# The late weight stream: both DMA queues share every set instead of taking sets in turn

### Which function is being tuned?

```python
def reference(x, c, w_ada, ...):                       # x (1, 512, 2048), c (1, 2048)
    mod = silu(c) @ w_ada + b_ada                      # six parts: shift, scale, gate, twice
    h = rms_norm(x, norm1_w) * (1 + scale1) + shift1
    proj = h @ w_in                                    # q, k, v of two branches, forget logits, two gates
    y_a = sliding_window_attention(...) @ w_o_swa      # 8 query heads, 2 key/value heads, sinks, rotary
    y_f = forgetting_attention(...) @ w_o_fox          # 8 heads, causal, cumulative log-decay bias
    merged = sigmoid(g_a) * y_a + sigmoid(g_f) * y_f
    x = x + gate1 * (merged @ w_out)
    h2 = rms_norm(x, norm2_w) * (1 + scale2) + shift2
    g, u = split(h2 @ w_ffn_in, 2)                     # 2048 x 2 * 5632
    return x + gate2 * ((silu(g) * u) @ w_ffn_out)     # 5632 x 2048
```

### What was edited?

From unit 196 to unit 307 every set of 4 units is loaded by two transfers of 2 MB: SyncE loads partitions 0 to 63 and GpSimd partitions 64 to 127. TensorE waits for both before it uses a unit of the set. The bytes, the slots, the order of the sets and what each load waits for stay. The pairs before and the last 20 units are as they were.

```diff
-def soft(n, size):
-    return size == IN_ROW and (n - SWITCH) // IN_ROW % 2 == 1
...
+SET_SLOTS = sorted({slot for n, size, slot, before in TRANSFERS if size == IN_ROW})
+SET_COUNT = {n + e: (slot, len([m for m, other, at, held in TRANSFERS if other == IN_ROW and at == slot and m <= n]))
+             for n, size, slot, before in TRANSFERS if size == IN_ROW for e in range(size)}
...
         def _(sp):
             for m, (n, size, slot, before) in enumerate(TRANSFERS):
-                if soft(n, size):
-                    continue
...
-                    sp.dma_start(slots(slot, size), stream_in[:, o:o + size * UNIT]).then_inc(raw_landed[slot], 16)
+                    mine = P // 2 if size == IN_ROW else P
+                    sp.dma_start(slots(slot, size)[0:mine], stream_in[0:mine, o:o + size * UNIT]).then_inc(raw_landed[slot], 16)
...
             pool.wait_ge(p_out, PAIRS)
             for n, size, slot, before in TRANSFERS:
-                if soft(n, size):
+                if size == IN_ROW:
                     for used, j in [UNITS[u] for u in before]:
                         pool.wait_ge(unit_done, j + 1)
                     o = n * UNIT
-                    g.dma_start(slots(slot, size), stream_in[:, o:o + size * UNIT]).then_inc(soft_landed[slot], 16)
+                    g.dma_start(slots(slot, size)[P // 2:P], stream_in[P // 2:P, o:o + size * UNIT]).then_inc(
+                        other_landed[slot], 16)
...
             def landed(n):
-                (slot, by_pool), count = LANDING[n]
-                pe.wait_ge(soft_landed[slot] if by_pool else raw_landed[slot], 16 * count)
+                sem_, count = LANDING[n]
+                pe.wait_ge(raw_landed[sem_], 16 * count)
+                if n in SET_COUNT:
+                    slot, sets = SET_COUNT[n]
+                    pe.wait_ge(other_landed[slot], 16 * sets)
```

More of the change, by code:

```diff
@@ L125, in ring @@
         wait_for.append((n, size, slot, [holder[slot + e] for e in range(size) if slot + e in holder]))
-        counted = (slot, soft(n, size))
-        landings[counted] = landings.get(counted, 0) + 1
+        landings[slot] = landings.get(slot, 0) + 1
         for e in range(size):
@@ L130, in ring @@
             slots.append(slot + e)
-            uses[n + e] = (counted, landings[counted])
+            uses[n + e] = (slot, landings[slot])
         n += size
@@ L171 @@
 RAW_SLOT, LANDING, TRANSFERS = ring(len(UNITS))
-SOFT_SLOTS = sorted({slot for n, size, slot, before in TRANSFERS if soft(n, size)})
+SET_SLOTS = sorted({slot for n, size, slot, before in TRANSFERS if size == IN_ROW})
+SET_COUNT = {n + e: (slot, len([m for m, other, at, held in TRANSFERS if other == IN_ROW and at == slot and m <= n]))
+             for n, size, slot, before in TRANSFERS if size == IN_ROW for e in range(size)}
 LAST_G = f"fo{OG - 1}"
@@ L321, in build @@
         raw_landed = [sem(f"raw_landed{i}") for i in range(RAW_RING + MORE_RAW)]
-        soft_landed = {slot: sem(f"soft_landed{slot}") for slot in SOFT_SLOTS}
+        other_landed = {slot: sem(f"other_landed{slot}") for slot in SET_SLOTS}
         out_landed = sem("out_landed")
@@ L1081, in ada @@
                 n, macs = AT["a", a], AK * (a - A_HEAD)
-                (slot, by_pool), count = LANDING[n]
-                dve.wait_ge(raw_landed[slot], 16 * count)
+                sem_, count = LANDING[n]
+                dve.wait_ge(raw_landed[sem_], 16 * count)
                 if s == 0 and i >= 6:
```

### What did one profiled run look like?

How to read it: one execution, slowest core, us unless ns; L and a number is a source line. 1 busy time by engine, 2 the same in 40 slices (tenths; PEclk the granted TensorE clock), 3 DMA queues, 4 the chain that set the end, 5 groups by cost and what they waited for, 6 DMA issues and landing times.

```text
span 1033.0 us, 11807 instructions; the slowest of 8 cores (1028.9 to 1033.0 us)
## 1 busy us (share of the span) xinstructions
PE 867.7 (84%) x4694; PEld 471.2 (46%) x4694; DVE 218.1 (21%) x277; ACT 103.3 (10%) x244; POOL 21.1 (2%) x37
## 2 busy tenths in 40 slices
PE   3769989999998779999999956587777777777998
PEld 1123334444444334456566534354444444444555
DVE  0220034872863775002101101000000000000000
ACT  1301023004101000110212100000000000000000
POOL 0000000000000000021000000000000000000000
PEclk9968978888889988888889979698777777777888
DMA  8999999999999999999999999999999999999997
GB/s 280 343 342 343 334 344 342 344 348 343 337 346 345 342 348 342 347 337 344 343 341 345 344 341 348 333 336 345 341 343 347 345 343 344 348 344 343 343 343 239
DMA packets 22164, 349.99 MB, mean 339 GB/s; under 512 B 2464, under 2 KB 3488, under 8 KB 4064
## 3 DMA queue, kind: packets, MB, share of 16 engines
q1 hardware_dynamic: 19728, 290.24, 81.7%
q0 software_dynamic: 2016, 58.72, 16.5%
q10 hardware_dynamic: 368, 0.28, 0.1%
HBM read 348.71 MB, written 0.52 MB: 338 GB/s over the span
## 4 chain that ended last, share of the span: by engine, by line
PE 50%; DMA 45%; another core or an unknown queue 2%; ACT 1%; issue 1%; SPq 0%; DVE 0%; ACTq 0%; DVEq 0%; POOLq 0%
DMA first_raw<-stream 41%; PE bank L671 22%; PE bank L541 21%; DMA more_raw<-stream 4%; PE bank L518 2%; PE bank L836 1%; PE bank L817 0%; ACT hid L876 0%; PE bank L819 0%; PE bank L818 0%; PE bank L526 0%; PE bank L495 0%; PE bank L708 0%; PE bank L713 0%
## 5 line engine op out<-in xcount | busy, mean ns | idle before, releaser
L541 PE MATMUL bank<-first_raw,hid 128*128 128x512 f32 x544 | 283.2, 684 | 20.4 <-DMA first_raw<-stream 15.2
L671 PE MATMUL bank<-first_raw,st_h 128*64 128x256 f32 x1792 | 248.7, 444 | 52.0 <-DMA first_raw<-stream 51.9
L671 PEld LDWEIGHTS bank<-first_raw,st_h 128*64 128x64 f32 x1792 | 152.8, 160 | 142.5 <-issue 79.2
L541 PEld LDWEIGHTS bank<-first_raw,hid 128*128 128x128 f32 x544 | 116.0, 218 | 173.8 <-issue 173.8
L1092 DVE SCALAR_TENSOR_TENSOR acc<-first_raw,cact,acc 128x1024 f32<-128x1024 f32 x120 | 154.1, 1284 | 67.5 <-DMA first_raw<-stream 57.9
L671 PE MATMUL bank<-first_raw,st_u 128*64 128x256 f32 x512 | 71.3, 443 | 16.7 <-DMA first_raw<-stream 16.6
L671 PE MATMUL bank<-more_raw,st_h 128*64 128x256 f32 x384 | 52.0, 433 | 16.9 <-DMA more_raw<-stream 16.8
L518 PE MATMUL bank<-first_raw,cact 128*32 128x512 f32 x256 | 38.4, 728 | 30.6 <-DMA first_raw<-stream 16.2
L671 PEld LDWEIGHTS bank<-first_raw,st_u 128*64 128x64 f32 x512 | 45.5, 159 | 40.2 <-issue 22.9
L1251 DVE TENSOR_TENSOR hu<-bank,silu_g 128x256 f32<-128x256 f32 x11 | 4.7, 425 | 259.9 <-PE bank L671 259.9
L671 PE MATMUL bank<-first_raw,st_m 128*64 128x256 f32 x256 | 34.9, 430 | 16.9 <-DMA first_raw<-stream 16.9
(11 more groups left out here) (169 smaller groups left out, 350.8 us busy)
## 6 DMA issues: line engine op xcount, KB each, us to landing
first_raw<-stream SPq DMA_DIRECT2D x102, 2048.0 KB, 27.9
first_raw<-stream POOLq DMA_DIRECT2D x14, 4096.0 KB, 38.2
more_raw<-stream SPq DMA_DIRECT2D x7, 4096.0 KB, 39.5
first_raw<-stream SPq DMA_DIRECT2D x7, 4096.0 KB, 39.6
hid<-x_t SPq DMA_DIRECT2D x2, 2048.0 KB, 23.0
more_raw<-stream SPq DMA_DIRECT2D x2, 2048.0 KB, 34.2
first_raw<-stream SPq DMA_DIRECT2D x4, 1024.0 KB, 34.3
more_raw<-stream SPq DMA_DIRECT2D x3, 1024.0 KB, 37.5
```

Source lines behind the costliest of these rows:

```text
L541: return mm(o, lhsT=cut(hid, k)[:, toks], rhs=cut(raw[RAW_SLOT[AT["w", w]]], j, UN), start=k == 0, stop=k == KD - 1)
L671: last = mm(acc_bank[half * OWN:(half + 1) * OWN, 0:HALF], lhsT=cut(st, k, OWN), rhs=raw[slot][:, j * UN + half * HALF:j * UN + (half + 1) ...
```

### What were the times without the change?

| what | before |
|---|---|
| median of the timed runs | 1034.62 us |
| time of the profiled execution | 1034.55 us |
| its span, slowest core (all cores) | 1033.0 us (1028.9 to 1033.0) |
| busy: PE, DVE, ACT, POOL | 867.7, 218.1, 103.3, 21.1 us |
| read from HBM | 348.71 MB, 338 GB/s over the span |
| chain that ended last | PE 50%, DMA 45% |
| mean granted TensorE clock, die 0 and die 1 | 0.822, 0.850 |

### Did it help?

Slower: a run takes 17.5% more time than it did.

The changed kernel takes 1216.32 us (1212.43 to 1218.4 in 4 runs) against 1034.51 us for the kernel before on the same chip: a ratio of 1.1752, 95% interval 1.1735 to 1.177. The predicted 1034.5 us was out by 182 us, and the kernel is slower.

The account below looks back on a forecast made before the run. The prediction took the kernel, where the change acts, as bound by the DMA engines' weight stream. Removed 0, added well under 1 us, 0 to 1 us on the path: 1034.5 us, with 8 chances in 10 for 1030 to 1039 us.

Parts of the forecast that it names:

- bound by the stream: From 780 to 880 us: DMA engines busy all the time at 346 GB/s, PE busy 78.88 of 100 us, waiting for weights.
- 448 more packets: In the 28 sets: halves of 64 rows cost 448 more small packets against some 22,000; with issue, well under 1 us.
- two sets travel together and land nearly together: Sets before the change: landing together 38.36 us from issue; afterwards one alone about every 12.2 us, helping only if queues ran dry.
- 0 to 1 us, for issue and packets: Whole change: removed 0, added well under 1 us of issue and packets, 0 to 1 us on the path.
- the cost of a lower rate: Loads of the sets: the main sum held no term for a fall in rate; a fall appeared only as the slower side.
- 343 GB/s with one queue and 346 with two: Weight stream: one queue alone reached 343 GB/s before unit 196, two reach 346 after it.
- a MB cost the same on both queues: The two load queues: both 0.281% a MB, so moving bytes between them gains nothing.
- The rival: Loads of the sets: 64 rows spread less well over 16 DMA engines; 3% less rate, 10 us, 1045 us; slower side 0.22.

### Why was the prediction wrong?

**The cause.** The changed kernel took 1216.32 us in place of 1034.51 because a transfer of 32 KB rows whose partitions all lie in 0 to 63, or all in 64 to 127, runs at a lower rate than one that spreads evenly over both halves. (The lower half was also measured with nothing else in flight, the upper one never.) In the middle of the sets the rate fell from 342 to 346 GB/s to 226 to 247 GB/s. For their 117.4 MB the slowest core went at some 230 GB/s, and that is 168 of the 180 us on the slowest core's span (117.4 MB / 230 GB/s = 511 us, / 343 GB/s = 342 us). With the same queues, packets, bytes and 64 rows per transfer, but the rows landing in the even and the odd partitions, the kernel took 1053.2 us against 1055.03 us before, ratio 0.9983 (0.9961 to 1.0004). With the landing left in halves and the rows read from HBM even and odd, it took 1236.56 us, in one run, against the same 1055.03.

**What held.** That the stage is bound by the stream, with TensorE waiting, was right, and it is why the whole loss shows in the time. That 448 more packets and the sharing itself cost next to nothing was right too: the run with the even and the odd partitions has exactly these packets, at a ratio of 0.9983, and with each set shared by units, 2 and 2, all 128 partitions in both transfers, the ratio was 1.0017 (0.9999 to 1.0034), so 3.6 us at most. None of that is what decided.

**A reading that was wrong and did no harm.** The prediction said that before the change two sets travel together and land nearly together, and that the change would make them land singly. They landed singly already, 10 and 14 us apart by turns (803.5, 813.5, 828.1 us on core 2). After the change TensorE takes one every 18.6 us, and it is the rate that sets this.

**The step that failed.** The forecast added 0 to 1 us, for issue and packets, and put the cost of a lower rate at nothing. It took the rate, 343 GB/s with one queue and 346 with two, as a property of the DMA engines and carried it over, since a MB cost the same on both queues. But every large transfer of the kernel before had all 128 partitions as its target. The rows showed that the rate doesn't depend on the queue; they could not show that it doesn't depend on the partitions. A profile gives a rate only for the shapes that it holds, and this change made a new one. The term put at nothing measured 168 us.

**The rival, and its size.** The prediction did name the side on which it would lose, that 64 rows spread less well over the 16 DMA engines, and priced it at 3% of the rate, 10 us, with no row behind the 3%; even that price, 1045 us, lay outside its range of 1030 to 1039 us. The measured loss of rate is 33% (343 to 230), 168 us. The way was not the one named either: 64 rows are no hindrance. Into the even or the odd partitions they came in at 339 GB/s. Loaded alone, partitions 32 to 95 came in at 363 GB/s over share (294 GB/s at a DMA share of 0.81), and partitions 0 to 63 alone at 205 GB/s, at a share of 1.00. The range was too narrow for a change that left the one shape that the trace had measured.

**Why two halves at once don't add up.** The prediction never asked it, and the change rests on it. With the lower half loaded alone, the other left out, the rate was 203 to 208 GB/s on all cores. With both halves on one queue, so that they mostly go one after the other, the rate was 215 GB/s and the kernel took 1253.8 us; with a half on each queue it was 227 to 230 on the slowest core, and over all cores 226 to 247 against 213 to 226. So the second queue gives back 7% on the slowest core, and not the third that is missing. In the single packets of the changed kernel (core 0, 750 to 950 us) a row took 2.07 us in the median at moments when 8 of the 16 engines wrote the lower half (SyncE's queue) and 8 the upper (GpSimd's), and about 2.35 us when 12 or more wrote the same one; before the change it was some 1.5 us, however the engines stood on the two queues. The rows get faster when the two halves are written evenly, but stay far from 1.5 us. How engines and partitions hang together inside the chip is not shown by a run.

The Trainium skill, page "SBUF — State Buffer", section "Door 1: The DMA port swizzle", says that partitions 0 to 63 reach only 8 of the 16 DMA ports of SBUF, and 32 to 95 by its table reach all 16; it gives 196 GB/s at 1 MiB for 0 to 63, with 218 as the asymptote. By that rule the change would have been slow, and the trace agrees: 205 GB/s for 0 to 63 alone. Its section "Can I just issue two DMAs to hit both halves?" says that two transfers at once, at partitions 0 and 64, gave only 6% more than a single one. Here the gain is somewhat larger, from 205 GB/s with the lower half alone to 226 to 247 with both in flight (10 to 20%), and as there it is far from double.

**What stays open.** With partitions 0 to 95 on one queue and 96 to 127 on the other the kernel took 1265.0 us against 1039.17 us (ratio 1.2141, 1.2094 to 1.2188), at 208 GB/s, although the 96 reach into both halves, and a row took 2.5 to 2.6 us on both queues. So the rate isn't the sum of the rows per half, and reaching into both halves unevenly isn't enough; I have no account of it that a run has tested.

### What carries over to other kernels?

Give a large load all 128 partitions, and share work between queues by columns or by turns, not by blocks of partitions (0 to 63 and 64 to 127 made this kernel 1.1752 times as long, 0 to 95 and 96 to 127 1.2141 times). If 64 it must be, take them evenly from below and above partition 64: a step of 2, or 32 to 95, which was measured only with nothing else in flight. Read GB/s and not the DMA share: the share read 1.00 at 346 and at 205 GB/s alike. And before a measured rate is carried over, ask whether any transfer in the trace has the shape that the change makes.

### What did the runs show of the hardware that was not expected?

- A row of 32 KB took one DMA engine 1.51 us in the kernel before, 2.29 us in the changed one and 2.56 us with the lower half alone.
- The queues are not served alike: with a half each, issued within 0.5 us of each other, GpSimd's landed after 31.5 us and SyncE's after 64.2 us, so that SyncE's was the one waited for. With the sets shared by units it was 31.6 and 40.6 us, at no cost that shows. The 16 engines finish SyncE's half far apart: one such half (core 1) had its first engine done at 813.0 us and its last at 835.4, while GpSimd's halves were done by all 16 within some 4 us.
- The 96-and-32 split, at 208 GB/s, (partitions 0 to 95 and 96 to 127) is slower than 64 and 64, at 227 to 230 on the slowest core.
